# Prompt attention over the memory: the first four tiles' value products and their gating stand two loop steps later

**Profile.** The page is one execution under the profiler, slowest core; times in us unless marked ns, Lnnn a source line. Parts: engine busy times, 40 slices in busy tenths (PEclk is TensorE's granted clock), DMA queues, the critical chain, the costliest instruction groups (busy, mean ns, idle before and its releaser), DMA issues.

```text
span 777.4 us, 12489 instructions; the slowest of 8 cores (755.8 to 777.4 us)
## 1 busy us (share of the span) xinstructions
PE 707.6 (91%) x4545; PEld 410.0 (53%) x4545; DVE 292.3 (38%) x513; ACT 220.3 (28%) x453; POOL 218.6 (28%) x290
## 2 busy tenths in 40 slices
PE   5878969999999999899989969889899999999995
PEld 2434446456766568565656645556565554444442
DVE  0554636674100201433342332423433354423334
ACT  3151544352112312211112333208741121112122
POOL 7241254212000301754653653314222110000001
PEclk9879999999999999999999999999999999999999
DMA  9854180795350397998768294939906902433422
GB/s 214 162 183 156 38 279 10 94 179 83 84 78 1 50 190 113 178 169 175 156 148 145 47 167 70 177 56 121 178 2 186 199 2 75 175 149 129 196 109 109
DMA packets 65518, 97.78 MB, mean 126 GB/s; under 512 B 4641, under 2 KB 51250, under 8 KB 60722
## 3 DMA queue, kind: packets, MB, share of 16 engines
q0 software_dynamic: 52080, 44.11, 40.6%
q1 hardware_dynamic: 13378, 52.87, 20.0%
HBM read 125.18 MB, written 15.89 MB: 181 GB/s over the span
## 4 chain that ended last, share of the span: by engine, by line
PE 61%; DMA 18%; ACT 5%; DVE 5%; issue 5%; POOL 4%; SPq 1%; DVEq 0%; ACTq 0%; POOLq 0%
PE P L321 19%; PE P L707 16%; PE P L327 12%; DMA ss<-S0f 9%; DMA ck<-ckT 4%; PE P L431 3%; DMA wss_f<-wsTs 2%; PE T L344 2%; PE P L334 2%; PE P L355 1%; DMA bias_s<-biasS 1%; POOL Sb L1407 1%; PE P L456 1%; PE P L690 1%; DMA cv<-cv 1%
## 5 line engine op out<-in xcount | busy, mean ns | idle before, releaser
L321 PE MATMUL P<-hT,W 128*128 128x384 bf16 x1536 | 265.5, 331 | 3.0 <-ACT branchT L777 3.0
L321 PEld LDWEIGHTS P<-hT,W 128*128 128x128 bf16 x1536 | 151.3, 100 | 100.8 <-issue 10.4
L707 PE MATMUL P<-wo,branchT 128*128 128x512 bf16 x576 | 124.6, 379 | 0.0
L327 PE MATMUL P<-W,hT 128*128 128x384 bf16 x576 | 96.5, 329 | 0.0
L707 PEld LDWEIGHTS P<-wo,branchT 128*128 128x128 bf16 x576 | 56.3, 98 | 67.5
L327 PEld LDWEIGHTS P<-W,hT 128*128 128x128 bf16 x576 | 56.6, 99 | 37.2 <-issue 1.5
L777 ACT ACTIVATE branchT<-P 128x384 bf16<-128x384 f32 x48 | 23.2, 490 | 110.6 <-PE P L321 106.4
L1249 DVE TENSOR_TENSOR ysl<-P,xres 128x512 f32<-128x512 f32 x36 | 24.9, 691 | 75.0 <-PE P L707 75.0
L334 PE MATMUL P<-ones_b,ident 128*128 128x512 bf16 x128 | 35.0, 424 | 8.7 <-POOL maskT L1323 7.6
L939 ACT ACTIVATE xres<-ysl 128x2048 f32<-128x2048 f32 x8 | 15.3, 1910 | 95.3 <-DVE ysl L1249 95.3
L1388 POOL TENSOR_SCALAR Vp<-vb,blockmask 128x768 bf16<-128x768 bf16 x16 | 38.8, 2425 | 6.5 <-PE P L545 6.5
(11 more groups left out here) (186 smaller groups left out, 853.9 us busy)
## 6 DMA issues: line engine op xcount, KB each, us to landing
W<-w_in POOLq DMA_DIRECT2D x14, 1536.0 KB, 17.4
xf<-xpre SPq DMA_DIRECT2D x8, 1024.0 KB, 9.3
xf<-xp SPq DMA_DIRECT2D x8, 1024.0 KB, 6.2
wo<-w_out POOLq DMA_DIRECT2D x4, 2048.0 KB, 30.5
xres<-xp SPq DMA_DIRECT2D x8, 1024.0 KB, 5.0
yp<-ysl SPq DMA_DIRECT2D x8, 1024.0 KB, 4.0
S0f<-s SPq DMA_DIRECT2D x16, 288.0 KB, 6.4
ss<-S0f SPq DMA_DIRECT2D x16, 288.0 KB, 4.6
```

The lines of the kernel that those rows point to most:

```text
L321: ins = pe.matmul(P[b][0:m, 0:n], lhsT=w[:, k, c0:c0 + m], rhs=act_T[:, k, t0:t0 + n], start=(k == 0), stop=(k == 15))
L327: ins = pe.matmul(P[b][:, 0:n], lhsT=act_T[:, k, t0:t0 + 128], rhs=w[:, k, c0:c0 + n], start=(k == 0), stop=(k == 15))
L707: ins = pe.matmul(P[b][:, 0:512], lhsT=branchT[:, k, t * 128:(t + 1) * 128], rhs=wo[q][:, k, :], start=(k == 0), stop=(k == 15))
```

**Starting point.**

- median of 3 runs: 777.8 us (775.88 to 778.49)
- the profiled execution: 778.42 us
- span of its slowest core (core 6): 777.4 us; the cores lie between 755.8 and 777.4 us
- busy on core 6: TensorE 707.6 us (91%), VectorE 292.3, ScalarE 220.3, GpSimd 218.6
- mean granted TensorE clock on core 6: 0.967 of full speed
- chain that ended last: TensorE 61%, DMA 18%, ScalarE 5%, VectorE 5%, issue 5%, GpSimd 4%

**Reference program.**

```python
def memory_attention(q, mk, mv):
    s = jnp.einsum('bthd,bnhd->bhtn', q, mk).astype(jnp.float32) * (HD_X ** -0.5)
    p = jax.nn.softmax(s, axis=-1)
    return jnp.einsum('bhtn,bnhd->bthd', p.astype(mv.dtype), mv)

    # in mixer_layer
    o_x = memory_attention(x_q.reshape(bn, t, H_X, HD_X), mk, mv).reshape(bn, t, D_X)
    branches = jnp.concatenate([a_o * jax.nn.silu(a_g), o_b * jax.nn.silu(b_g),
                                o_x * jax.nn.silu(x_g)], axis=-1)
    y = x + branches @ w_out
```

**Change tried.** The value products of tiles 0 to 3 stand behind step 6 of the loop and no longer behind step 4, and so do their four gating products on VectorE. Nothing else is changed; the same instructions run on the same data. Since each step and each set of value products takes four banks, later users of the ring get the same banks from step 7 on.

```diff
@@ TensorE: for n in range(9): scores(n), fill, transposes(n-1), fill
                 if n >= 1:
                     xp_tr(n - 1)
                 fill(f[1:])
-                if n == 4:
+                if n == 6:
                     pe.wait_ge(S["PT"], at("PT", 3))
                     for h in range(4):
                         xp_out(0, h)
```

**Outcome.** Run time went down by 0.65%.

The changed kernel takes 773.1 us (median of 7 runs, 769.68 to 776.0) beside 778.5 us of the kernel before in the same series. The ratio is 0.9935 with a 95% interval of 0.9907 to 0.9963: 0.65% faster, about 5.1 us, with 2.9 to 7.2 us inside the interval. That is faster by over 0.3%.

A forecast was written before the change was run, and what follows sets the result against it. The prediction took TensorE to bound the stage, busy but for one wait. Idle time of 2.22 us plus 1.7 us of lower clock made 3.9 us less: 773.9 us, between 772.2 and 776.4 us.

The forecast's parts named there:

- What bounds the stage: Attention loop: TensorE sets the end of the stage, busy without a gap but for one wait of 2.22 us.
- Why the copy was late: Step 4: ScalarE, late by its exponentials, table loads and SiLUs, makes the copy of tile 3's probabilities only at 556.31 us.
- The wait as a term, 2.22 us: Behind step 4: TensorE's idle time before tile 3's copy goes, as two steps later the copy has long been there; 2.22 us.
- The clock as a term, 1.7 us: After the wait: granted clock of 0.83 over 10 us loses about 1.7 us of full-speed work, which the change wins back.
- The two groups that the prediction compared: After the wait: eight value matmuls, 2.61 against 1.74 us; next 16 projection matmuls, 3.14 against 2.60 us; together 1.4 us.
- That the idle time brings the clock down: Behind step 4: with the idle time goes what brought the clock down, about 1.7 us of full-speed work.
- What VectorE would hold up: Moved gating products hold VectorE up ahead of tile 7's maxima by an estimated 1.2 us, with 2.4 us to spare.
- Whether the gain reaches the end: Behind the loop: what follows, loads too, is released by the last value product and moves up with it.
- The total: Whole kernel: 3.9 us less, 773.9 us; faster by over 0.3% 0.80, within 0.3% 0.17, slower 0.03.

**Why the prediction was right, and where it was loose.**

The main cause: in the kernel before, TensorE stood idle for 2.2 to 2.4 us behind step 4 of the attention loop on every core, waiting for ScalarE's copy of tile 3's transposed probabilities. On four of the eight cores its clock then fell, which cost another 1.7 us. With the products two steps later neither occurs, and the loop takes 58.3 to 58.5 us where it took 60.7 to 62.5 us. Proof is the kernel in which the products were moved but the wait was left behind step 4: it ran at 1.001 (0.9973 to 1.0046) of the kernel before, against 0.9935 (0.9907 to 0.9963) for the change as made.

- **What bounds the stage.** The prediction said that TensorE is busy through the loop but for that one wait. That held, with one small exception: a wait of 0.59 to 0.66 us for a gate on VectorE stands in the loop's first scores, before and after alike. The stage after the change takes 58.3 to 58.5 us on all cores, and on core 6 TensorE is busy for 57.67 of 58.33 us.
- **Why the copy was late.** In step 4 ScalarE does a table load of 1.28 us, four exponentials, another table load of 1.28 us, a SiLU of 0.49 us and only then the copy of 1.01 us. With the copy put ahead of the second table load and the SiLU, the wait fell to 0.42 to 0.64 us and the kernel ran at 0.9948 (0.9914 to 0.9982), with the products where they had been. The Trainium skill, page "ScalarE activation tables: per-element evaluation and per-set limits", section "What a function is on this engine", states that two functions in different sets are one table load of 1283 ns apart; the trace agrees with 1.28 us for each change between exponential and SiLU.
- **The wait as a term, 2.22 us.** Right. On cores whose clock had not fallen the loop shortened from 60.7 us to between 58.3 and 58.5 us, so by 2.2 to 2.4 us. Where that is more than the idle time, the rest is overlap: the timeline gives a block of 16 matmuls 2.76 us, but a group that need not wait starts 2.60 us after the block's start, so that idle time counted from the block's end leaves out 0.16 us.
- **The clock as a term, 1.7 us.** Right in size, too general in reach. The prediction read a granted clock of 0.83 over 10 us on core 6 and took it for a part of the gain. The fall cost 1.7 us (29.19 against 27.51 us from the first product to the end of the loop), but on four of the eight cores only. One core's timeline can't show that; the other seven can. The gain is 3.9 to 4.2 us on the cores with the fall and 2.2 to 2.4 us on the others. The forecast of 3.9 us was the sum for the first kind, and core 5, second slowest in that execution at 775.7 us, was of the other. The two groups that the prediction compared, the value matmuls and the next projection block, gave 1.4 us; the scores between them (0.85 against 0.44 us) were left out, and the value matmuls take 1.89 us and not 1.74 us behind a pause at full clock, which together makes 1.7 us.
- **That the idle time brings the clock down.** Right, as a condition that does not always strike. With the same wait filled with ten throw-away matmuls the loop took 60.6 to 60.7 us on all eight cores: the time of the wait stayed and the slow group was gone. In the kernels without a pause of over 0.7 us in the loop (products one or two steps later, or the copy made earlier) no core of 24 had a loop of over 59.1 us. The Trainium skill, page "TensorE: Matmul & The Clock Gate", section "What's actually happening", says that "the default state is throttled, and activity releases the throttle". The traces fit that: the granted clock stays at 1.00 (2.4 GHz) in the stretch where the wait is gone.
- **What VectorE would hold up.** An estimated 1.2 us at tile 7's maxima, with 2.4 us to spare. The direction was right and the size somewhat high. Tile 7's maxima start 1.72 us after its scores where they started 0.81 us after them, so 0.9 us later; tile 7's probabilities are done at 574.35 us and their transposes start at 575.89 us, with 1.5 us still to spare. No wait came back.
- **Whether the gain reaches the end.** Right. The load of biases behind the loop is released by the last value product and moved up with it; behind the loop the cores take 187 to 191 us before and 187 to 189 us after. The 191 us are one core on which that load came late: TensorE paused for 1.94 us, and its clock fell once more.
- **The total.** Forecast 3.9 us, measured about 5.1 us with an interval of 2.9 to 7.2 us. The loop accounts for 2.2 to 4.2 us by core, 3.2 us on the mean of the eight. The spans of all runs say the same: the mean over the eight cores is 762.8 us in the 7 runs of the changed kernel, 766.1 us in 25 runs of the kernel before (in a later series), and 766.0 us in 10 runs of the kernel that kept the wait. So the change is worth about 3.2 us to a core, and the forecast was near the measured time of the slowest core in part by luck: it put the full price of the clock on every core, and the slowest core's time differs by several us from one execution to the next (769.7 to 776.0 us after the change). The part of the 5.1 us beyond the loop's gain is not shown to belong to the change. The attention loop begins anywhere from 507.6 to 527.6 us on the eight cores before and from 506.1 to 526.2 us after, through the same instructions, and which core is slowest is settled mostly there; the late load behind the loop, worth 3.3 us, settled it in the execution of the kernel before.

**What to carry to other kernels.**

Where an in-order engine consumes a result right behind its producer, compare when the result is ready with when it is asked for, and put other ready work between them; here one step of 6.1 us was enough and the second added nothing (the loop took 58.3 to 58.4 us with the products one step later, 58.3 to 58.5 us with two). Check what else the moved work delays by its slack (here 2.4 us, of which 0.9 us was used). Before a fall of the clock goes into a sum, look at the same place on every core: the wait is on all of them, the fall may be on half.

**What the runs showed of the hardware.**

A pause of TensorE of 2.2 to 2.4 us was followed by a lower clock on four of eight cores in the kernel before and on four of eight (in part other ones) in the kernel that kept the wait in its place; pauses of 0.4 to 0.7 us in this loop were followed by none. Behind the loop a pause of 1.94 us was followed by a fall, and pauses of 0.2 to 1.4 us at the same place, in all six kernels, by none. Each fall in the loop cost the same, 1.7 us. Which core it strikes changes: core 2 had none in the first kernel and one in the second, core 1 the reverse. What decides it for a given core was not tried.
